# Four changes to the order of work in a hybrid mLSTM and attention layer

## What was changed

Squares: each of the eight tiles is squared by ScalarE into one of four buffers; VectorE adds pairs and then two pairs, and TensorE sums four tiles at a time into banks 2 and 3 (it summed two at a time into banks 0 and 1). The sums of the core's own rows go before the last of these, and the first keys no longer wait for the logarithm. Loads: the pieces of `ga` 1 go ahead of the second x piece `xc` (0, 1). Odd heads but the last write their output to the second bank of the pair, and do not wait for the reader of the bank pair. The branch product of pair 2 goes from behind `av` 7 to the end, and is accumulated with that of pair 3; the three unread matmuls go.

```diff
-            order += [("wa", j - 1)] if j > 0 else [("az", 0)]
+            order += [("az", 0)] if j == 0 else [("wa", j - 1)] if j < PAIRS - 1 else []
...
+    if name == ("wa", PAIRS - 1):
+        return [(kind, j, p) for j in (PAIRS - 2, PAIRS - 1) for p in range(2)]
...
-EARLIER = [("wa", PAIRS - 1, p) for p in range(2)]
-LOADS = [piece for piece in LOADS if piece not in EARLIER]
-LOADS[LOADS.index(("gb", 2, 0)):LOADS.index(("gb", 2, 0))] = EARLIER
-FORWARD = {("ga", 1, 0): [("xc", 0, p) for p in range(2)]}
+FORWARD = {("gb", 0, 0): [("wa", PAIRS - 2, p) for p in range(2)], ("gb", 2, 0): [("wa", PAIRS - 1, p) for p in range(2)],
+           ("ga", 1, 0): [("xc", 0, 0)], ("ga", 2, 0): [("xc", 0, 1)]}
...
-        squares = [kin[:, LEFT:LEFT + S], ky[:], ktan[:], mgate[:]]
+        squares = [(kin[:, LEFT:LEFT + S], ky[:], ktan[:], mgate[:])[i] for i in (0, 1, 2, 3, 1, 3, 2, 0)]
...
+        def output_at(h):
+
+            return HALF if h % 2 == 1 and h < AH - 1 else 0
...
+            def four_summed(q):
+
+                pe.wait_ge(squares_added, 3 * (q + 1))
+                for half in range(2):
+                    mm = pe.matmul(ps[:, 2 + half, :], ones[:], squares[4 * q][:, half * HALF:(half + 1) * HALF],
+                                   start=(q == 0), stop=(q == 1))
+                mm.then_inc(x_summed, 1)
...
-                if t % 2 == 1:
-                    j = t // 2
-                    pe.wait_ge(squares_added, j + 1)
-                    for half in range(2):
-                        mm = pe.matmul(ps[:, half, :], ones[:], squares[2 * j % 4][:, half * HALF:(half + 1) * HALF],
-                                       start=(j == 0), stop=(t == KT - 1))
-                    mm.then_inc(x_summed, 1)
+                if t == 4:
+                    four_summed(0)
...
             mm.then_inc(own_stats, 1)
+            four_summed(1)
...
+            keys(("mk", 0), (0,))
             pe.wait_ge(x_a.sem, x_a.after("ln"))
-            keys(("mk", 0), (0,))
             logits()
...
-                begin(name)
+                if output_at(h) == 0:
+                    begin(name)
...
+            def last_branches():
+
+                name = ("wa", PAIRS - 1)
+                weights_ready(name)
+                pe.wait_ge(ot_v, PAIRS - 1)
+                for half in (1, 0):
+                    if half == 0:
+                        pe.wait_ge(*ring_read(("gb", 3)))
+                    product(ring(name, half * HALF, HALF), lambda a, k: oT[:, a, k],
+                            lambda b, k: part_of(name, k, b, half * HALF, HALF), 2, stop=False)
+                pe.wait_ge(ot_v, PAIRS)
+                for half in range(2):
+                    mm = product(ring(name, half * HALF, HALF), lambda a, k: oT_last[:, a, k],
+                                 lambda b, k: part_of(name, 2 + k, b, half * HALF, HALF), 2, start=False)
+                    if half == 0:
                         mm.then_inc(branch_half, 1)
                 mm.then_inc(ring_done, 1)
...
-                    if j > 0:
+                    if j == 0:
+                        own_rows(("az", 0))
+                    elif j < PAIRS - 1:
                         branch_a(j - 1)
-                    else:
-                        own_rows(("az", 0))
...
             output_transposed(PAIRS - 1)
-            unread(3)
-            branch_a(PAIRS - 1)
+            last_branches()
...
             for k in range(KT):
                 x_low(k)
-                if k == 0:
-                    dve.tensor_tensor(squares[0], xraw[:, 0], xraw[:, 0], ALU.mult).then_inc(squared_v, 1)
                 if k % 2 == 1:
...
+                    dve.wait_ge(squared_a, k + 1)
+                    dve.tensor_tensor(squares[k - 1], squares[k - 1], squares[k], ALU.add).then_inc(squares_added, 1)
+                if k % 4 == 3:
+                    dve.wait_ge(squares_added, 3 * (k // 4) + 2)
+                    dve.tensor_tensor(squares[k - 3], squares[k - 3], squares[k - 1], ALU.add).then_inc(squares_added, 1)
...
-                    dve.wait_ge(yb_v, PAIRS - 1)
+                    dve.wait_ge(yb_v, PAIRS - 2)
...
-                    else:
+                    elif j < PAIRS - 1:
                         branch_add(j - 1)
...
-                if t >= 4:
-                    act.wait_ge(x_summed, t // 2 - 1)
-                act.activation(squares[t % 4], xraw[:, t], ACT.Square).then_inc(squared_a, 1)
+                if t == KT - 1:
+                    act.wait_ge(x_summed, 1)
+                elif t >= 4:
+                    act.wait_ge(squares_added, t - 3)
+                act.activation(squares[t], xraw[:, t], ACT.Square).then_inc(squared_a, 1)
...
             x_high(0)
+            x_square(0)
...
-            act.activation(rstd[:], banks(0), ACT.Ln, bias=eps[:], scale=1.0 / D).then_inc(x_a.sem, 1)
+            act.activation(rstd[:], banks(2), ACT.Ln, bias=eps[:], scale=1.0 / D).then_inc(x_a.sem, 1)
```

More of the change, by code:

```diff
@@ L222, in block_kernel @@
         xres = sb("x_residual", [P, D], at=late_scope)
-        sb("late_rest", [P, 2, PIECE], at=late_scope)
+        oT_last = sb("oT_last", [P, 2, 2, P], F32R, at=late_scope)
+        sb("late_rest", [P, 2 * PIECE - 4 * P], at=late_scope)
         late_scope.close()
@@ L394, in block_kernel @@
         gate_ones_p = sem("gate_ones_set")
-        squared_v = sem("x_squared_by_vector")
         squares_added = sem("x_squares_added")
@@ L592, in _ @@
             pool.wait_ge(tri_p, 1)
-            pool.wait_ge(x_summed, KT // 2)
+            pool.wait_ge(x_summed, 2)
             pool.memset(gate_rows[PARTS:PARTS + 1], 1.0).then_inc(gate_ones_p, 1)
@@ L844, in queries @@
                 transposes(("qt", j), lambda k: qa[:, k * P:(k + 1) * P], 2)
-            def unread(count):
-                for _ in range(count):
-                    pe.matmul(ps[:, 7, :], kT[:, 0, 0, 0:P], kT[:, 0, 0, 0:HALF], start=True, stop=True)
             def values_a(n):
@@ L906, in a_output @@
                 pe.wait_ge(v_v, 2 * (2 * (h // 2) + 2))
-                begin(name)
+                if output_at(h) == 0:
+                    begin(name)
                 cols = slice(e * AV, (e + 1) * AV)
                 for k in range(KT):
-                    pe.matmul(ring(name, 0, 2 * AV), pT[:, 0, k], vs[:, :, k, cols], start=(k == 0), stop=False)
-                    mm = pe.matmul(ring(name, 0, AV), pT[:, 1, k], vs[:, 0, k, cols], start=False, stop=(k == KT - 1))
+                    pe.matmul(ring(name, output_at(h), 2 * AV), pT[:, 0, k], vs[:, :, k, cols], start=(k == 0), stop=False)
+                    mm = pe.matmul(ring(name, output_at(h), AV), pT[:, 1, k], vs[:, 0, k, cols], start=False, stop=(k == KT - 1))
                 mm.then_inc(ring_done, 1)
@@ L921, in branch_a @@
                                  lambda b, k: part_of(name, k, b, half * HALF, HALF), 2)
-                    if j == PAIRS - 1 and half == 0:
+                mm.then_inc(ring_done, 1)
+            def last_branches():
[12 more added lines that the diff above has]
+                    if half == 0:
                         mm.then_inc(branch_half, 1)
@@ L1507, in head_added @@
                 dve.wait_ge(o_copied, h + 1)
-                dve.tensor_tensor(osum[:], ring(("pv", h), 0, AV), osum[:], ALU.add).then_inc(o_added, 1)
+                dve.tensor_tensor(osum[:], ring(("pv", h), output_at(h), AV), osum[:], ALU.add).then_inc(o_added, 1)
             def gated(h):
@@ L1554, in output_low @@
                 dve.wait_ge(ot_a, j + 1)
-                low(oT[:, 1], ring(("ot", j), 0, COLS).rearrange("p (e s) -> p e s", e=2), oT[:, 0]).then_inc(ot_v, 1)
+                dst = oT_last if j == PAIRS - 1 else oT
+                low(dst[:, 1], ring(("ot", j), 0, COLS).rearrange("p (e s) -> p e s", e=2), dst[:, 0]).then_inc(ot_v, 1)
             for h in range(AH):
@@ L1690, in _ @@
                 high_part(i)
-            act.wait_ge(x_summed, KT // 2)
-            act.activation(rstd[:], banks(0), ACT.Ln, bias=eps[:], scale=1.0 / D).then_inc(x_a.sem, 1)
+            act.wait_ge(x_summed, 2)
+            act.activation(rstd[:], banks(2), ACT.Ln, bias=eps[:], scale=1.0 / D).then_inc(x_a.sem, 1)
             act.wait_ge(x_a.sem, x_a.after("ln"))
@@ L1914, in output_high @@
                 done(("ot", j))
-                high(oT[:, 0], ring(("ot", j), 0, COLS).rearrange("p (e s) -> p e s", e=2)).then_inc(ot_a, 1)
+                dst = oT_last if j == PAIRS - 1 else oT
+                high(dst[:, 0], ring(("ot", j), 0, COLS).rearrange("p (e s) -> p e s", e=2)).then_inc(ot_a, 1)
             def softmax_exp(h):
@@ L1935, in head_rstd @@
                     act.wait_ge(o_v, h)
-                high(osum[:], ring(("pv", h), AV, AV)).then_inc(o_copied, 1)
+                high(osum[:], ring(("pv", h), output_at(h) + AV, AV)).then_inc(o_copied, 1)
                 act.wait_ge(o_added, h + 1)
@@ L1960, in _ @@
                     a_values_high(h + 1)
```

(2 more changed lines are left out.)

## The program it belongs to

```python
xn = _rmsnorm(x, pre_g)
proj = xn @ w_in                      # m_qk, m_v, m_g, m_o, m_z, a_q, a_k, a_v, a_z, g_merge
...
h_a = jax.nn.sigmoid(m_o) * h.reshape(B, S, M_WIDTH) * jax.nn.silu(m_z)
...
o = _diff_attention(aq, ak, av, lam)  # 8 heads, a_v 128 wide
o = _rmsnorm(o, a_norm_g).astype(jnp.float32) * (1.0 - lam_init)
h_b = o * jax.nn.silu(a_z)
g = jax.nn.sigmoid(g_merge + b_merge)
g_a, g_b = jnp.split(g, 2, axis=-1)
y = g_a * (h_a @ w_branch_m) + g_b * (h_b @ w_branch_a)
out = y @ w_out
return x + _rmsnorm(out, post_g)
```

## Where the time went without the edit

| what | before |
|---|---|
| median of 3 runs | 515.64 us (514.35 to 517.16) |
| the profiled execution: time, span | 517.15 us, 515.4 us |
| spans of cores 0 to 7, us | 514.6, 509.6, 511.7, 512.6, 515.4, 514.1, 513.0, 509.2 |
| TensorE busy, VectorE, ScalarE (core 4) | 494.9, 274.9, 198.3 us |
| TensorE busy in 116.0 to 133.7 us, cores 0 to 7 | 15.83, 17.70, 16.20, 16.21, 15.56, 15.71, 16.44, 17.70 us |
| granted clock in 133.7 to 146.5 us, cores 0 to 7 | 0.87, 1.00, 1.00, 1.00, 0.87, 0.87, 1.00, 1.00 |
| 32 matmuls of line 638 from 117.83 us (core 4) | 7.07 us |
| ScalarE's wait for TensorE before the square at 18.05 us | 2.67 us |
| three matmuls of line 849 from 489.27 us | 0.94 us |

### Profiler output for the unedited kernel

How to read it: one execution, slowest core, us unless ns; L and a number is a source line. 1 busy time by engine, 2 the same in 40 slices (tenths; PEclk the granted TensorE clock), 3 DMA queues, 4 the chain that set the end, 5 groups by cost and what they waited for, 6 DMA issues and landing times.

```text
span 515.4 us, 6851 instructions; the slowest of 8 cores (509.2 to 515.4 us)
## 1 busy us (share of the span) xinstructions
PE 494.9 (96%) x2767; PEld 423.2 (82%) x2767; DVE 274.9 (53%) x479; ACT 198.3 (38%) x328; POOL 61.2 (12%) x31
## 2 busy tenths in 40 slices
PE   4999999999899999899999999999999999999985
PEld 2368888888688888788998889988899887998865
DVE  5787898979753542251444427444274442744632
ACT  4782254444463441312355033350333513334421
POOL 0000020100000000103300222032320323201000
PEclk9899999999899999999999999999999999999998
DMA  7973033618798425449203047010480104706911
GB/s 214 334 250 122 1 95 110 196 37 242 239 240 265 134 77 138 136 135 295 97 0 124 17 131 251 11 41 11 142 245 11 42 11 142 245 11 226 321 65 42
DMA packets 27439, 70.23 MB, mean 136 GB/s; under 512 B 2960, under 2 KB 11920, under 8 KB 27408
## 3 DMA queue, kind: packets, MB, share of 16 engines
q1 hardware_dynamic: 21504, 65.76, 41.5%
q10 hardware_dynamic: 5904, 4.04, 2.9%
HBM read 67.17 MB, written 0.52 MB: 131 GB/s over the span
## 4 chain that ended last, share of the span: by engine, by line
PE 85%; DMA 5%; DVE 5%; ACT 2%; issue 2%; SPq 1%; ACTq 0%; DVEq 0%
PE ps L630 54%; PE ps L638 18%; DMA w_raw<-pieces 4%; PE ps L888 2%; PE ps L910 2%; DMA x_tiles<-xT 1%; PE ps L681 1%; PE ps L900 1%; PE ps L695 1%; PE ps L670 1%; PE ps L911 1%; DVE conv_out L1127 1%; ACT x_split L1653 1%; PE ps L829 1%; DVE x_split L1047 1%
## 5 line engine op out<-in xcount | busy, mean ns | idle before, releaser
L630 PE MATMUL ps<-x_split,w_split 128*128 128x512 f32 x576 | 134.7, 393 | 0.0
L630 PEld LDWEIGHTS ps<-x_split,w_split 128*128 128x128 f32 x576 | 107.7, 188 | 23.4 <-issue 1.1
L600 POOL TENSOR_TENSOR w_split<-w_raw,w_split 128x1024 fp32r<-128x1024 f32 x24 | 59.5, 2492 | 379.2 <-ACT w_split L1653 379.2
L630 PE MATMUL ps<-w_split,x_split 128*128 128x256 f32 x768 | 94.1, 284 | 0.1
L630 PEld LDWEIGHTS ps<-w_split,x_split 128*128 128x128 f32 x768 | 92.6, 192 | 1.8 <-issue 1.8
L638 PE MATMUL ps<-w_raw,x_own_f 128*128 128x256 f32 x352 | 80.5, 386 | 2.3 <-issue 2.2
L638 PEld LDWEIGHTS ps<-w_raw,x_own_f 128*128 128x128 f32 x352 | 67.4, 194 | 12.7 <-issue 3.3
L630 PE MATMUL ps<-pT_m,w_split 128*128 128x512 f32 x192 | 45.5, 396 | 0.0
L630 PEld LDWEIGHTS ps<-pT_m,w_split 128*128 128x128 f32 x192 | 36.0, 188 | 8.5
L1653 ACT ACTIVATE w_split<-w_raw 128x1024 fp32r<-128x1024 f32 x32 | 32.5, 1049 | 25.6 <-DMA w_raw<-pieces 23.7
L1456 DVE SCALAR_TENSOR_TENSOR v_split<-ps,rstd_columns,v_split 128x256 fp32r<-128x256 f32 x32 | 13.9, 479 | 42.8 <-ACT v_split L1653 42.8
(11 more groups left out here) (252 smaller groups left out, 628.7 us busy)
## 6 DMA issues: line engine op xcount, KB each, us to landing
w_raw<-pieces SPq DMA_DIRECT2D x90, 512.0 KB, 7.2
late_raw<-pieces SPq DMA_DIRECT2D x12, 512.0 KB, 12.6
x_tiles<-xT SPq DMA_DIRECT2D x8, 512.0 KB, 10.3
branch_raw<-pieces SPq DMA_DIRECT2D x8, 512.0 KB, 6.4
turn_in<-k_f ACTq DMA_DIRECT2D x16, 64.0 KB, 2.1
k_f<-turn_in ACTq DMA_DIRECT2D x16, 64.0 KB, 2.8
x_own_raw<-xoT SPq DMA_DIRECT2D x1, 528.0 KB, 16.5
order_mask<-consts SPq DMA_DIRECT2D x1, 512.0 KB, 18.8
```

What stands on the lines that cost most here:

```text
L600: pool.tensor_tensor(parts_of(piece)[:, 1], load_of(piece)[0][:], parts_of(piece)[:, 0].bitcast(F32), ALU.subtract).then_inc(w_low_pool, 1)
L630: mm = pe.matmul(dst, st(a, k), mv(b, k), start=(start and k == 0 and n == 0), stop=(stop and k == count - 1 and n == len(PASSES) - 1))
```

## A guess before measuring

TensorE, busy 96% of the span, was taken as the bound. 515.6 - 3.9 (gate piece 1's loads) - 0.8 (start) - 1.2 (odd heads) + 0.6 (joined branch) + 1.0 (clock) = 511.3 us, range 508.3 to 514.2.

## Timing with the edit

Change in run time: +0.97%.

The changed kernel took 520.63 us (median of four executions, 520.45 to 521.68) beside 515.92 us for the kernel before: ratio 1.0097, 95% interval 1.0066 to 1.0128. It is slower by about 1%.

What follows compares the result with a forecast made beforehand.

Steps and rivals of the forecast that it cites:

- the clock's term: After the new idle of 2 us before head 6's output: a lower clock, up to 1.7 us more, taken as +1.0.
- `ga` 1's loads: Gate piece 1, loaded ahead of the second x piece: 2.2 us wait and 1.7 us slow matmuls vanish, -3.9 us.
- The joined branch with its clock: Pair 2's product moved to the end: net +0.6 us, plus 1.0 us for a lowered clock; +1.6 us.
- the other parts: Gate piece 1's earlier loads -3.9, earlier first keys -0.8, odd heads' removed wait -1.2: together -5.9 us.
- The way to a slower kernel that the prediction named: Gate piece 1 still late, clock lowered at gaps before head 6 and at the start: 518.4 us; slower 0.04.
- The branch without the clock: Pair 2's product moved: middle gains 0.8 us; end pays about 3.0 against 0.94 and 0.60 removed; net +0.6.
- The start: Before the first keys: own-row sums earlier, no wait for the logarithm, ScalarE's 2.67 us wait gone; -0.8 us.
- The odd heads: At the odd heads' outputs: no more wait for the gate's copy, -1.2 us.

Runs made afterwards that it cites:

- the branch joined alone: The kernel before with only pair 2's branch product moved to the end and joined with pair 3's: 519.96 us, ratio 1.0066.
- the pause alone: The changed kernel with the joined product undone, plus one wait of about 2 us before pair 2's product: 519.75 us, ratio 1.0072 to the kernel before.

## Review

### Why the prediction was wrong

The forecast was 511.3 us, faster with a chance of 81 in 100; the kernel took 520.6 us against 515.9 us before, and is slower.

**Main cause.** Moving the branch product of pair 2 to the end took away the matmuls that had covered VectorE's copies of head 7's values. TensorE then stands idle for 1.9 us ahead of head 6's output, on every core, and its granted clock falls behind this pause: first, on some cores, to the lower level of 1.2 GHz (0.50 in stretches of 1 us), then, 10 to 14 us behind the pause and on a pair of cores or two, to 0.81 of full speed until the end. With eight unread matmuls in the pause, and nothing else changed, the kernel took 513.9 us. With the branch undone alone it took 513.8 us, and with a 2.0 us wait put into that kernel, on another chip, 519.8: 5 to 6 us for a pause of 2.

**The step that failed** was the clock's term: "a 2 us idle may lower the clock as it did at 133.75, up to 1.7 us more; I take 1.0". The fall right behind the pause was sized rightly. From head 6's scores (the first product of a head) to head 7's, core 6 took 31.8 us and core 0, which keeps its clock, 30.1. The second fall was not foreseen at all: from head 7's scores to the last matmul core 6 took 46.9 us and core 0 took 40.8. That is 1.7 + 6.1 = 7.8 us between two cores of one execution, against the 1.0 in the sum. The idle time at 131 us in the kernel before, which served as the model, had been followed by the first fall only. A second step was mis-sized, that of `ga` 1's loads, below. The joined branch with its clock had been put at +1.6 us and cost 6.8; the other parts had been put at -5.9 and gave -1.75. These two misses make up the 9.3 us between forecast and result. The way to a slower kernel that the prediction named, late `ga` 1 loads and short falls at two new gaps (518.4 us), is not what came: the loads were in time.

**The branch without the clock** was nearly right: forecast -0.8 us ahead of head 7 and +1.4 us behind; from core 4 before to core 0 after it was -0.4 and +1.2 (30.5 to 30.1, 39.6 to 40.8). With the pause filled the join is neither gain nor loss.

**`ga` 1's loads**: the mechanism was right, the size of 3.9 us was not. Core 4's idle 2.19 us and the slow 8.81 us behind it are gone. But the size was read off the slowest core of one execution. From the first keys to weighted x the eight cores of the kernel before took 110.3 to 114.7 us, 112.5 in the mean, those of the changed kernel 110.6 to 111.5, 110.9 in the mean: 1.6 us. Two cores never had the wait. The profiled execution of the kernel before was also longer than most: its spans had a mean of 512.5 us, those of all 19 executions beside the experiments 511.5. With the branch undone all other parts together gained 1.75 us (ratio 0.9971), where 3.9 + 0.8 + 1.2 = 5.9 had been forecast; the mean of the spans fell from 511.5 to 509.8 us, so not only the slowest core gained less.

**The start** had been put at -0.8 us and gave nothing that can be measured. In five profiled executions with the new start (the changed kernel twice, the branch undone, the pause filled, the pause alone) the first keys start at 32.4, 31.8, 31.9, 31.6 and 31.8 us in the mean of the cores; in three with the old one (the kernel before, the branch joined alone, the squares undone) at 32.0, 32.1 and 31.7. VectorE does two additions more and one square less, where the prediction counted one addition. The timeline of the changed kernel, core 6:

```profile
22.29 3.21 PE L671 MATMUL ps<-conv_in,ones 128*128 128x512 f32 x4
...
25.60 1.06 ACT L1690 ACTIVATE conv_in<-x_tiles 128x1024 f32<-128x1024 f32 x1 [2.91 <-PE ps L671]
...
31.82 1.88 PE L671 MATMUL ps<-conv_out,ones 128*128 128x512 f32 x4
33.13 6.05 PE L634 MATMUL ps<-x_split,w_split 128*128 128x512 f32 x24
```

The last of the eight squares needs the buffer that TensorE's first sum of four reads. That sum ran at a low clock (0.59 from 22.0 to 25.6 us) and took 3.21 us where the last one took 1.88, and ScalarE waited 2.91 us for it. So the wait of 2.67 us that the change was to remove had moved to a later tile, where less time is left to make it good. With the squares undone alone the kernel took 517.6 us, 3.0 less than the changed kernel; as its first keys start no earlier than when the changed kernel ran again, the start does not account for this, and what does is open.

**The odd heads** gave about what was forecast, 1.2 us: the wait for the gate's copy is gone on all eight cores, and the stretch from head 0's scores to head 6's went from 194.2 to 192.8 us in the mean of the cores. A part came back as a wait for VectorE's copies of the values, 1.3 us on core 6. This part was not tried alone.

### What to carry to other kernels

Before a product is moved, look at what it hid: here 2.96 us of matmuls covered a copy, and the pause behind them, not their new place, was the cost. A new pause of TensorE can cost more than its length: one of 2.0 us on all cores, put alone into this kernel, cost 5 to 6. So fill it with work, or with unread matmuls, before anything else is judged. And take a gain from all cores, and from more than one execution: the core with the largest wait promised 3.9 us here, and the mean of the eight was 1.6.

### What the runs showed of the hardware

TensorE's granted clock has a third value here, between its two levels of 1.2 and 2.4 GHz. It is 0.81 in the windows, it came on cores 2, 3, 6 and 7 in one execution and on 0, 1, 6 and 7 in another, so both cores of a neighbouring pair each time. It began 10 to 14 us behind a pause of 1.9 us that all cores make at the same place of the program, and it lasted until the end. The same eight cores had been busy at 1.00 for the 300 us before the pause. It needs no fall to the half clock first: cores 2 and 3 had none. In each of the first four executions of the changed kernel some pair had mean clocks of 0.981 or less; in the sixteen of the two kernels without the pause (the branch undone, the pause filled) no core was under 0.984.

By the Trainium skill, "TensorE: Matmul & The Clock Gate", Part 1, an array that stands idle falls to 1.2 GHz, and a peak-current limiter can take a whole die to 13/16 of full speed while several of its cores run dense matmuls. The value of 13/16 agrees with the 0.81 of the windows, and the lower level with the 0.50 behind the pause, for which 1.9 us of idle time was enough here, on four of the eight cores. That the whole die goes does not hold in the two profiled executions, where two cores of a die were at 0.81 and the other two at 1.00; and dense matmuls alone did not bring it, as all eight cores ran them at 1.00 for the 300 us before the pause. Why the pause sets it off was not tried: that all cores start again together and draw current at once would fit, but is only an argument.
